# Spatial biases spread by TensorE, spatial weights loaded first, w_out in 4 KB rows, a merged last group

### What is the reference?

```python
def gmlp_spatial_gating(z, ln_g, ln_b, w_s, b_s):
    z = jax.nn.gelu(z)
    u, v = jnp.split(z, 2, axis=-1)
    v = layer_norm(v, ln_g, ln_b)
    ...
    w = jnp.where(mask[None], w_s, jnp.zeros((), w_s.dtype))
    sg = jnp.einsum('hij,bnjhc->bnihc', w, vb) + b_s.T[None, None, :, :, None]
    return u * sg.reshape(bsz, s, A_WIDTH)

def swiglu(x, w_gate, w_up, w_down):
    return jnp.einsum('bsf,fd->bsd', jax.nn.silu(jnp.einsum('bsd,df->bsf', x, w_gate)) * jnp.einsum('bsd,df->bsf', x, w_up), w_down)

def reference(...):
    h = x
    for _ in range(DEPTH):          # DEPTH = 1
        xn = rms_norm(h, norm1_g)
        z = jnp.einsum('bsd,de->bse', xn, w_in)
        z_a = z[..., :2 * A_WIDTH]
        z_b = z[..., 2 * A_WIDTH:]
        y_a = gmlp_spatial_gating(z_a, gmlp_ln_g, gmlp_ln_b, gmlp_w_s, gmlp_b_s)
        y_b = conformer_conv_module(z_b, conv_w, conv_b, conv_ln_g, conv_ln_b)
        y = jnp.concatenate([y_a, y_b], axis=-1)
        h = h + jnp.einsum('bse,ed->bsd', y, w_out)
        h = h + swiglu(rms_norm(h, norm2_g), w_gate, w_up, w_down)
    return rms_norm(h, final_norm_g)
```

### What was edited?

The biases come as one row of 512 numbers, which TensorE spreads over 128 partitions through a column of ones and ScalarE copies to SBUF, in place of a transfer of 128 equal rows. The transfer of the spatial weights is issued ahead of the wait for the input weights. w_out lies in DRAM as [8, 128, 1024], so that each piece read is 4 KB. In two groups, the transposition of the next group's first tile is issued ahead of the second reload of the convolution input. The units of the last two portions are reordered so that their units of the last group come last, and their down projections are accumulated together in PSUM; the last tile is added, squared and put out in halves of 512 columns, one on VectorE and SyncE's queue, the other on ScalarE and its queue.

```diff
-UNITS = [(p, g) for p in range(NP) for g in range(NG)]
+UNITS = [(p, g) for p in range(NP - 2) for g in range(NG)] + [(p, g) for p in (NP - 2, NP - 1) for g in range(NG - 1)]
+UNITS += [(NP - 2, NG - 1), (NP - 1, NG - 1)]
...
+FINAL = 4 * (NU - 5)
+LAST = [(NU - 2, c) for c in range(PORTIONS[NP - 2])] + [(NU - 1, c) for c in range(PORTIONS[NP - 1])]
...
-    wout_d = din("w_out", [128, 8 * D])
+    wout_d = din("w_out", [8, 128, D])
...
             load_x_first(1)
+            sp.dma_start(out=bsrow[0:1, :], in_=bsb_d[0:1, :]).then_inc(s["d_bs"], 16)
             load_x_first(2)
             load_x_first(3)
             sp.dma_start(out=xh[0:HALO, :], in_=xh_d).then_inc(s["d_xh"], 16)
+            sp.dma_start(out=wstf[:], in_=wst_d.rearrange("p (h i) -> p h i", h=4)).then_inc(s["d_wst"], 16)
...
             sp.wait_ge(s["d_wb0"], 16)
-            sp.dma_start(out=wstf[:], in_=wst_d.rearrange("p (h i) -> p h i", h=4)).then_inc(s["d_wst"], 16)
             sp.wait_ge(s["a_sq1"], 4)
             for k in range(4):
                 load_x(4 + k)
-            sp.dma_start(out=bsb[:], in_=bsb_d.rearrange("p (h i) -> p h i", h=4)).then_inc(s["d_bsb"], 16)
...
                 store_h(g, 3)
-                if g == NG - 1:
-                    transpose_tile(1 + NT + 3)
+                transpose_tile(1 + NT + 3 if g == NG - 1 else tile_of(4 * g + 4))
                 load_hs(g, 1)
                 if g < NG - 1:
-                    for j in range(4):
+                    for j in range(1, 4):
                         transpose_tile(tile_of(4 * g + 4 + j))
...
-                    gp.dma_start(out=wout_f[:], in_=wout_d).then_inc(s["d_wout"], 16)
+                    gp.dma_start(out=wout, in_=wout_d.rearrange("c p n -> p c n")).then_inc(s["d_wout"], 16)
...
+            def down_last(j):
+
+                bk = PD_BANKS[j % 2]
+                wait_bank(bk, bk + 1)
+                for hf in range(2):
+                    for i, (ui, c) in enumerate(LAST):
+                        p = UNITS[ui][0]
+                        if j == 0 and hf == 0:
+                            pe.wait_ge(s[f"d_wd_{p % 2}"], 16 * load_count(p))
+                            pe.wait_ge(s["v_act"], CHUNKS[ui] + c + 1)
+                        ins = pe.matmul(bank(bk + hf), lhsT=actT[ui % 2][:, c, 128 * j:128 * j + 128],
+                                        rhs=wdb[p % 2][:, 1024 * c + 512 * hf:1024 * c + 512 * hf + 512],
+                                        start=(i == 0), stop=(i == len(LAST) - 1))
+                    if j == 3 and hf == 0:
+                        ins.then_inc(s["p_lh"], 1)
+                ins.then_inc(s["p_dn"], 1)
+                held[bk] = held[bk + 1] = (s["v_acc"], 4 * (NU - 2) + j + 1)
...
+            pe.wait_ge(s["d_bs"], 16)
+            pe.matmul(bank(6), lhsT=ones[0:1, :], rhs=bsrow[0:1, :], start=True, stop=True).then_inc(s["p_bs"], 1)
+            held[6] = (s["a_bs"], 1)
             pe.wait_ge(s["v_small"], 1)
...
-                    if c < 4:
+                    if c < 4 and ui < NU - 1:
                         down(ui - 1, c)
             for j in range(4):
-                down(NU - 1, j)
+                down_last(j)
...
             x_square(0)
+            act.wait_ge(s["p_bs"], 1)
+            act.copy(out=bsb, in_=bank(6).rearrange("p (h i) -> p h i", h=4)).then_inc(s["a_bs"], 1)
             x_square(1)
...
+            def accumulate_last(j):
+                t, bk = NT - 4 + j, PD_BANKS[j % 2]
+                if j == 3:
+                    dve.wait_ge(s["p_lh"], 1)
+                    dve.tensor_tensor(out=xres[:, t, 0:512], in0=xres[:, t, 0:512], in1=bank(bk), op=ALU.add).then_inc(
+                        s["v_lh"], 1)
+                    dve.wait_ge(s["p_dn"], 4 * (NU - 2) + j + 1)
+                    dve.tensor_tensor(out=xres[:, t, 512:1024], in0=xres[:, t, 512:1024], in1=bank(bk + 1),
+                                      op=ALU.add).then_inc(s["v_acc"], 1)
...
-                    dve.wait_ge(s["d_bsb"], 16)
+                    dve.wait_ge(s["a_bs"], 1)
```

More of the change, by code:

```diff
@@ L22 @@
 HEAD = 2
-UNITS = [(p, g) for p in range(NP) for g in range(NG)]
+UNITS = [(p, g) for p in range(NP - 2) for g in range(NG)] + [(p, g) for p in (NP - 2, NP - 1) for g in range(NG - 1)]
+UNITS += [(NP - 2, NG - 1), (NP - 1, NG - 1)]
 NU = len(UNITS)
+CHUNKS = [sum(PORTIONS[p] for p, _ in UNITS[:ui]) for ui in range(NU + 1)]
+FINAL = 4 * (NU - 5)
+LAST = [(NU - 2, c) for c in range(PORTIONS[NP - 2])] + [(NU - 1, c) for c in range(PORTIONS[NP - 1])]
 HALO = 32
@@ L35 @@
 SEMS = (
-    "d_cpk", "d_g1", "d_xh", "d_x0", "d_x1", "d_x2", "d_x3", "d_wb0", "d_wb1", "d_wv0", "d_wv1", "d_wu", "d_wst", "d_bsb", "d_wout",
+    "d_cpk", "d_g1", "d_xh", "d_x0", "d_x1", "d_x2", "d_x3", "d_wb0", "d_wb1", "d_wv0", "d_wv1", "d_wu", "d_wst", "d_bs", "d_wout",
     "d_g2", "d_g3", "d_wa_0", "d_wa_1", "d_wb_0", "d_wb_1", "d_wm", "d_wd_0", "d_wd_1", "d_hsth", "d_hst0", "d_hst1", "d_hst2", "d_hst3", "d_hs0", "d_hs1",
-    "d_T0", "d_T1", "d_y0", "d_y1", "d_y2", "d_y3",
-    "a_warm", "a_sq1", "a_T", "a_gv", "a_gu", "a_th", "a_thh", "a_cT", "a_cn", "a_si", "a_sq2", "a_sl", "a_sq3",
+    "d_T0", "d_T1", "d_y0", "d_y1", "d_y2", "d_y3", "d_yh",
+    "a_warm", "a_bs", "a_sq1", "a_T", "a_gv", "a_gu", "a_th", "a_thh", "a_cT", "a_cn", "a_si", "a_sq2", "a_sl", "a_sq3", "a_lh", "a_oh",
     "v_small", "v_grow", "v_cw", "v_wst", "v_ones", "v_bias", "v_xs", "v_glu", "v_gluh", "v_vst", "v_vn", "v_tmp", "v_ya", "v_cst",
-    "v_res", "v_act", "v_acc", "v_out",
-    "p_T", "p_g", "p_rs", "p_zh", "p_zb", "p_zv", "p_sp", "p_zu", "p_cv", "p_E1", "p_E2", "p_F", "p_gu", "p_dn",
+    "v_res", "v_act", "v_acc", "v_lh", "v_og", "v_out",
+    "p_T", "p_g", "p_bs", "p_rs", "p_zh", "p_zb", "p_zv", "p_sp", "p_zu", "p_cv", "p_E1", "p_E2", "p_F", "p_gu", "p_dn", "p_lh",
     "g_half", "g_eps", "g_r1", "g_rv", "g_rc", "g_nc", "g_r2", "g_r3",
@@ L151, in build_program @@
         g1row = place(o_out, [128, D], F32)
+        bsrow = place(o_out + 4096, [128, 512], F32)
         sigh = place(o_out + 8192, [128, 128], F32)
@@ L175, in build_program @@
         half = stats[:, 220:221]
+        ss3h = stats[:, 221:222]
         HALO_N = 4
@@ L194, in staging @@
             return hst[m % 2], s[f"d_hst{m % 2}"], 16 * ((m - 4) // 2 + 2 if m >= 4 else 1)
-        def ffn_chunk(p, g, c):
-            return NG * OFFS[p] + PORTIONS[p] * g + c
         def load_count(p):
@@ L313, in sync_program @@
             sp.dma_start(out=g3row[:], in_=rows_d[:, 2 * D:3 * D]).then_inc(s["d_g3"], 16)
-            for t in range(NT):
+            for t in range(NT - 1):
                 sp.wait_ge(s["v_out"], t + 1)
                 sp.dma_start(out=y_v[:, t, :], in_=ot[t % 4][:]).then_inc(s[f"d_y{t % 4}"], 16)
+            sp.wait_ge(s["v_out"], NT)
+            sp.dma_start(out=y_v[:, NT - 1, 0:512], in_=ot[3][:, 0:512]).then_inc(s["d_y3"], 16)
             for i in range(4):
                 sp.wait_ge(s[f"d_y{i}"], 16 * (NT // 4))
+            sp.wait_ge(s["d_yh"], 16)
         def pool_program(gp):
@@ L354, in y_rsqrt, with y_rsqrt_last @@
                 rsqrt(r3[:, t:t + 1], ss3[:, t:t + 1], RMS_EPS, "g_r3")
+            def y_rsqrt_last():
+                gp.wait_ge(s["a_sq3"], NT)
+                gp.wait_ge(s["a_lh"], 1)
+                i = n_eps[0] % 2
+                gp.tensor_scalar(out=eps[i], in0=ss3[:, NT - 1:NT], scalar1=ss3h, scalar2=RMS_EPS, op0=ALU.add,
+                                 op1=ALU.add).then_inc(s["g_eps"], 1)
+                n_eps[0] += 1
+                gp.wait_ge(s["g_eps"], n_eps[0])
+                gp.tensor_tensor(out=r3[:, NT - 1:NT], in0=eps[i], in1=half, op=ALU.pow).then_inc(s["g_r3"], 1)
             def load_gate_up(p):
@@ L422, in pool_program @@
                 load_down(p)
-            for t in range(NT):
+            for t in range(NT - 1):
                 y_rsqrt(t)
+            y_rsqrt_last()
         def tensor_program(pe):
@@ L561, in gate_up @@
                 p, g = UNITS[ui]
-                b, m = p % 2, ffn_chunk(p, g, c)
+                b, m = p % 2, CHUNKS[ui] + c
                 if p == 0 and c == HEAD:
@@ L582, in down @@
                 pe.wait_ge(s[f"d_wd_{p % 2}"], 16 * load_count(p))
-                pe.wait_ge(s["v_act"], ffn_chunk(p, g, n))
+                pe.wait_ge(s["v_act"], CHUNKS[ui + 1])
                 for hf in range(2):
@@ L688, in square @@
                     act.wait_ge(*last_square[-1])
-                act.activation(out=junk[0:npart, :], in_=src, func=AF.Square, scale=1.0 / 32.0,
+                act.activation(out=junk[0:npart, 0:src.shape[1]], in_=src, func=AF.Square, scale=1.0 / 32.0,
                                accum_out=out).then_inc(s[done], 1)
@@ L702, in y_square @@
             def y_square(t):
-                act.wait_ge(s["v_acc"], 4 * (NU - NG) + t + 1)
-                square(xres[:, t, :], 128, ss3[:, t:t + 1], "a_sq3", t + 1)
+                if t < NT - 1:
```

(51 more changed lines are left out.)

### What does the profiler show before the change?

The page is one execution under the profiler, slowest core; times in us unless marked ns, Lnnn a source line. Parts: engine busy times, 40 slices in busy tenths (PEclk is TensorE's granted clock), DMA queues, the critical chain, the costliest instruction groups (busy, mean ns, idle before and its releaser), DMA issues.

```text
span 719.0 us, 11073 instructions; the slowest of 8 cores (709.9 to 719.0 us)
## 1 busy us (share of the span) xinstructions
PE 685.2 (95%) x3694; PEld 316.7 (44%) x3694; DVE 312.3 (43%) x372; ACT 181.9 (25%) x297; POOL 93.0 (13%) x216
## 2 busy tenths in 40 slices
PE   3979988999999999999999999999999999999994
PEld 1534533544444544444444444444444444444441
DVE  3447354446455445433333333233433333335657
ACT  4332553383363242011010100101010101013333
POOL 3211332222212311100100000100010000001112
PEclk9998999999999999999999999999999999999998
DMA  8978887086169644392540000630015300002224
GB/s 192 174 209 151 124 205 121 8 201 129 45 120 167 110 58 91 78 166 50 94 82 1 1 1 0 118 59 1 0 21 98 59 0 1 1 1 89 88 118 175
DMA packets 51286, 61.26 MB, mean 85 GB/s; under 512 B 32001, under 2 KB 42369, under 8 KB 50082
## 3 DMA queue, kind: packets, MB, share of 16 engines
q1 hardware_dynamic: 46482, 36.97, 21.8%
q0 software_dynamic: 4752, 23.60, 18.9%
HBM read 66.29 MB, written 10.52 MB: 107 GB/s over the span
## 4 chain that ended last, share of the span: by engine, by line
PE 82%; DMA 10%; DVE 2%; issue 2%; POOL 1%; SPq 1%; ACT 1%; POOLq 0%; DVEq 0%; ACTq 0%
PE psall L573 42%; PE psall L586 20%; PE psall L555 6%; PE psall L511 4%; DMA arena<-x 3%; PE psall L453 3%; PE psall L498 3%; DMA h_scratch<-arena 3%; DMA arena<-w_in 2%; PE psall L477 2%; DMA arena<-arena 2%; PE psall L526 1%; ACT arena L689 1%; POOL arena L330 1%; SPq L247 1%
## 5 line engine op out<-in xcount | busy, mean ns | idle before, releaser
L573 PE MATMUL psall<-arena 128*128 128x512 bf16 x1408 | 316.9, 379 | 0.3 <-ACT arena L766 0.3
L573 PEld LDWEIGHTS psall<-arena 128*128 128x128 bf16 x1408 | 137.6, 98 | 166.3 <-issue 0.8
L586 PE MATMUL psall<-arena 128*128 128x512 bf16 x704 | 164.8, 379 | 1.2 <-DVE arena L935 1.2
L929 DVE TENSOR_TENSOR arena<-arena,psall 128x512 bf16<-128x512 f32 x88 | 60.5, 687 | 191.8 <-PE psall L573 183.8
L935 DVE TENSOR_TENSOR arena<-arena,psall 128x1024 f32<-128x1024 f32 x80 | 97.6, 1221 | 87.9 <-PE psall L586 87.8
L766 ACT ACTIVATE arena<-psall 128x512 f32<-128x512 f32 x88 | 52.2, 595 | 325.6 <-PE psall L573 325.5
L586 PEld LDWEIGHTS psall<-arena 128*128 128x128 bf16 x704 | 68.7, 98 | 85.0 <-issue 2.6
L689 ACT ACTIVATE arena<-arena 128x1024 bf16<-128x1024 f32 (+1 forms) x49 | 51.8, 1056 | 101.0 <-DVE arena L935 47.1
L326 POOL TENSOR_SCALAR arena<-arena 128x1 f32<-128x1 f32 (+1 forms) x81 | 22.2, 275 | 290.8 <-ACT arena L689 215.5
L453 PE MATMUL psall<-arena 128*128 128x512 bf16 x256 | 57.2, 379 | 0.0
L555 PE MATMUL psall<-arena 128*128 128x512 bf16 x256 | 55.9, 379 | 0.0
(11 more groups left out here) (59 smaller groups left out, 277.0 us busy)
## 6 DMA issues: line engine op xcount, KB each, us to landing
arena<-h_scratch SPq DMA_DIRECT2D x32, 270.0 KB, 8.3
arena<-x SPq DMA_DIRECT2D x16, 512.0 KB, 9.9
y<-arena SPq DMA_DIRECT2D x16, 512.0 KB, 2.6
arena<-w_gate POOLq DMA_DIRECT2D x9, 512.0 KB, 7.7
arena<-w_up POOLq DMA_DIRECT2D x9, 512.0 KB, 10.7
arena<-w_in POOLq DMA_DIRECT2D x3, 1024.0 KB, 19.9
arena<-w_down POOLq DMA_DIRECT2D x3, 1024.0 KB, 7.6
arena<-w_down POOLq DMA_DIRECT2D x2, 1280.0 KB, 17.3
```

What stands on the lines that cost most here:

```text
L573: ins = pe.matmul(bank(bk), lhsT=wt[:, 1024 * c + 128 * dc:1024 * c + 128 * dc + 128], rhs=hnT[g][:, dc, :], start=(dc == 0), stop=(dc == 7))
L586: ins = pe.matmul(bank(bk + hf), lhsT=actT[ui % 2][:, c, 128 * j:128 * j + 128], rhs=wdb[p % 2][:, 1024 * c + 512 * hf:1024 * c + 512 * hf ...
L929: dve.tensor_tensor(out=actT[ui % 2][:, c, :], in0=sl[m % 2], in1=bank(PU_BANKS[m % 2]), op=ALU.mult).then_inc(s["v_act"], 1)
```

### What were the times without the change?

| what | value |
|---|---|
| median of 3 runs | 719.96 us (719.61 to 720.2) |
| profiled execution, time | 720.55 us |
| its span on the slowest core | 719.0 us |
| spans of the 8 cores | 709.9 to 719.0 us |
| TensorE matmuls (PE) busy | 685.2 us, 95% of the span |
| VectorE (DVE) busy | 312.3 us, 43% |
| ScalarE (ACT) busy | 181.9 us, 25% |
| GpSimd (POOL) busy | 93.0 us, 13% |
| chain that ended last, PE | 82% |
| chain that ended last, DMA | 10% |

### What did the forecast say?

TensorE, busy in 95% of the span, was taken as the bound; 4.7 + 2.5 + 1.2 + 1.8 = 10.2 us, kept at 9.8 because the slowest core decides, gave 710.2 us, 8 in 10 between 706.0 and 714.5.

### What happened to the run time?

Run time went down by 1.2%.

The changed kernel took 711.11 us in the median, the kernel before, timed beside it, 719.79 us: a ratio of 0.988, 95% interval 0.9854 to 0.9905, so 8.7 us less. Some executions of every kernel ran slower, with one die of the chip at a lower granted clock (one of the four of the changed kernel took 789.66 us); the ratios compare the others alone. The forecast was 710.2. The profiled execution took 711.45 us, its spans by core 702.9 to 709.9 us (before 709.9 to 719.0). The lines are numbered anew: L495 is the projection that was L477, L516 was L498, L506 was L488, L529 the convolution, L591 the gate and up projections.

A forecast was written before the change was run, and what follows sets the result against it.

The forecast's parts named there:

- The biases: Spatial biases at the front: spread early, the gate comes before TensorE needs it; 5.7 us less 1 us, net 4.7.
- a wait of 4.0: TensorE's 4.04 us wait for the first gated product, behind VectorE's 6.91 us for the bias transfer, was to go.
- slow matmuls of 1.7: Eight matmuls behind the wait for the gated product took 3.57 us against 1.89 before it; about 1.7 us to gain.
- a delay of 1: At the front, spatial weights loading beside first tiles and input weights, and tile 1's square behind the row copy, cost 1 us.
- The transposed tiles: TensorE's 2.9 us wait for transposed tiles: earlier transposes and w_out in 4 KB pieces were to gain 2.5 us.
- The other reason: w_out in 4 KB pieces should let small transfers through sooner; counted within the 2.5 us for transposed tiles.
- The end: Tail of the kernel: merged down projection 1.2 us and halved last addition, square and output 1.8 us.
- the bank waits: Merged down projection, about 3.8 us per tile, outlasts the 1.22 us bank-freeing addition, so the 0.68 us wait and like go: 1.2.
- the halved last tile: Halving the last addition, square and output saves about 0.6 us each, 1.8 in all.
- The way to a slower kernel: Early weights and spread row delay first tiles 3 us, transpose delays two convolution reloads 2 to 3 each: 723; slower 0.03.

### Why was the prediction right?

It forecast 710.2 us, 9.8 below the kernel before, 8 in 10 between 706.0 and 714.5; 711.11 was measured, 8.7 below. The main cause of the gain is that TensorE no longer stands for the transfer of the spatial biases. On the slowest core that transfer took 18.7 us from issue to landing, VectorE waited 6.91 us for it with the later tiles behind it in its order, TensorE stood 4.04 us, and its granted clock fell from 1.00 to 0.50. As one row of 2 KB, spread by TensorE, the biases hold nothing up: the addition that needs them starts 6.2 us earlier (41.13 against 47.31 us) and waits only for the column sums of the spatial weights. With the spread row alone added to the kernel before, it took 717.2 us against 721.6, a gain of 4.45 us and half of the whole. With the transfer of 128 rows alone put back into the changed kernel, the second group started at 58.5 us, as in the kernel before (58.2) and not at 53.45, and the ratio to before was 0.9928, not 0.988 (the intervals overlap narrowly). What no run tells apart is the row and its place: the row is also issued at the start, and 128 equal rows issued that early were not tried.

Term by term:

- **The biases, 4.7 us net (a wait of 4.0, slow matmuls of 1.7, a delay of 1 against).** The start of the second group moved by 4.75 us in the median of the cores, but that it came so near is partly luck, for three sizes were off and cancel. The wait of 4.0 was read on the core that stood longest; the mean of the 8 cores is 3.1 us. The slow matmuls cost 2.6 us on that core, not 1.7 (only the first eight were counted), but in the mean just 0.5 us came back behind the wait, since on two cores the clock had not fallen and on six TensorE now stands 0.5 to 1.3 us for the next gated product. And the early spatial weights, put down as part of a 1 us delay, were a gain: TensorE had stood 0.2 to 2.5 us on the 8 cores (1.1 in the mean) for these weights before their column sums, and no longer does, so the gating matmuls ahead of the wait start 1.0 us earlier in the mean (44.2 against 45.2 us), as they do, within 0.3 us, in all five profiled kernels with early weights. The delay is seen only before that: GpSimd issued the transfer of the second part of the input weights 2.15 us later on the slowest cores, behind the square of tile 1, but the first matmuls on it start only 0.35 us later in the median (27.4 and 27.75).
- **The transposed tiles, 2.5 us.** Half right in cause, and the size is not settled. With the old order of the transposes alone put back, the ratio was 0.9917 (0.9887 to 0.9947), 2.7 us more than with the change but with overlapping intervals, and TensorE's wait for such tiles rose from 1.7 to 3.4 us in the mean of 8 cores. Over the eight profiled kernels (before, changed, and six with parts of the change) this wait is 3.1 us in the mean of the five with the old order and 1.5 in that of the three with the new, 1.6 us less; between the two profiles of before and after alone it fell by 0.4 us. The other reason, that w_out in 4 KB pieces lets the small transfers through sooner, was not borne out: with 32 KB rows alone put back, the wait was 1.0 us in the mean and two runs took 712.0 and 712.1 us, and over the eight kernels the load of w_out itself took 17.0 us in the mean with those rows and 19.6 with the pieces. Whether the pieces change the time by a microsecond is open.
- **The end, 3.0 us: 1.2 from the bank waits, 1.8 from the halved last tile.** Measured 2.75 on every core, and 2.7 us with the end alone (718.9 against 721.6), but split otherwise. On TensorE 1.65 went, more than the two waits of 0.47 and 0.68: the 32 matmuls ahead of the last eight took 8.6 us with these two stops (699.62 to 708.24) and 32 of the unbroken run about 7.0. The sixteen of a tile took 3.5 us, not 3.8, still far longer than the addition that frees the banks, as the step needed. On the chain behind TensorE 1.1 went in place of 1.8: addition, square and output saved 0.4 to 0.6 us each, 1.5 in all, but GpSimd's two operations in the midst of them took 1.97 us in place of 1.68, with the power at 1.30 in place of 0.55.
- **What the sum left out.** The terms make 10.2 us, cut to 9.8 for a reason (the slowest core may not be the one that gains) that no run tested; 8.7 were measured. One loss is seen in the traces: once the second group starts early, TensorE waits longer for the reloaded input of the convolution, 1.3 to 1.75 us in the mean in the five profiled kernels with the bias row and 0.5 to 0.9 in the three without. About 0.8 us (means of 1.5 and 0.7) are given back there. The rest is within the scatter: two executions with the same front, those of the kernel before and of the kernel with only its end changed, differed by 2 us in the mean from the second group to the first gate matmul.
- **The way to a slower kernel** (the row, the early weights and the waiting transpose hold the front back, 723) did not come. The square of tile 1 is held back by the copy of the row, but TensorE had waited for input weights behind it in any case (2.67 us before, 0.89 after; these matmuls start at 16.65 and 17.02 us), and the transpose was issued at 96.7 us, while the queue had to stand before the reload until 102.6 us in any case.

The share of the early spatial weights was not run alone. With the bias row alone the second group starts at 54.5 us, with the early weights beside it at 53.45 to 54.15, so they are worth up to 1 us of that start; without the bias row they bring it forward by nothing (58.5 against 58.2), since TensorE then only comes earlier to the wait. What they are worth at the end of the kernel stays open.

### What carries over to other kernels?

A small constant that is the same on all partitions can be fetched as one row and spread by an engine that is idle: the row, issued at the start, came 5.8 us after its issue, the 128 equal rows, issued behind the big loads, 18.7 us after theirs, and an in-order engine held everything behind that wait. Price a wait of TensorE with what its clock loses behind it, here 2.6 us on top of 4.04 on the slowest core, but read both on every core, and then ask what the earlier work will meet next: here the next gated product and the reload of the convolution input. Where a queue waits for a store in any case, put an issue that is already free ahead of that wait.

### What did the hardware show?

GpSimd's power for the last tile took 1.30 us on all 8 cores of the changed kernel, where the same operation has a median of 0.55 us (0.549 to 1.405 over 80 of them). Beside it VectorE scaled the tile before, an operation with two inputs in SBUF that ran from 704.07 to 705.36 us; the power ran from 704.47 to 705.77 and ended 0.41 us behind it. The kernel before shows the like one operation earlier: its last small GpSimd operation ahead of the power took 0.98 us, where its median is 0.19, and ended at 713.89 us, 0.04 us behind two such operations of VectorE (711.37 to 713.85), again on all 8 cores:

```profile
711.37 2.48 DVE L944 SCALAR_TENSOR_TENSOR arena<-arena 128x1024 f32<-128x1024 f32 x2
...
712.91 0.98 POOL L326 TENSOR_SCALAR arena<-arena 128x1 f32<-128x1 f32 x1 [1.09 <-ACT arena L689]
714.04 0.55 POOL L330 TENSOR_TENSOR arena<-arena 128x1 f32<-128x1 f32 x1
```

The Trainium skill ("SBUF — State Buffer", section "SBUF: two separate sides") says that VectorE and GpSimd share one pair of ports, and that a VectorE operation with two SBUF inputs, if it starts first, shuts out a GpSimd operation that reads SBUF until it has ended. The traces agree in the order of starts and ends, on 8 of 8 cores; no run moved the VectorE operation away, so the cause is not shown. Had the power taken 0.55 us there, the end would have come up to 0.75 us sooner (an estimate, the difference of the two times).
